# Every second weight unit through a second DMA queue, issued by GpSimd

**Profiler page.** How to read it: one execution, slowest core, us unless ns; L and a number is a source line. 1 busy time by engine, 2 the same in 40 slices (tenths; PEclk the granted TensorE clock), 3 DMA queues, 4 the chain that set the end, 5 groups by cost and what they waited for, 6 DMA issues and landing times.

```text
span 908.5 us, 9545 instructions; the slowest of 8 cores (892.4 to 908.5 us)
## 1 busy us (share of the span) xinstructions
PE 780.7 (86%) x3706; PEld 615.8 (68%) x3706; DVE 666.2 (73%) x522; ACT 600.2 (66%) x561; POOL 12.3 (1%) x14
## 2 busy tenths in 40 slices
PE   7999999998999999999987969899777767666765
PEld 7888888877888788898965646677555444444443
DVE  4856969798998865523277979899777777777775
ACT  5938787896563745543265768999777666566664
POOL 0500000000000000000000000000000000000000
PEclk9999999999999899999977999999999999999999
DMA  8848676689898977999999999999999999999992
GB/s 267 270 144 256 191 243 206 210 237 311 273 328 251 326 256 217 312 338 336 309 338 315 338 340 338 340 303 333 337 339 335 343 339 339 335 343 339 339 323 63
DMA packets 37884, 265.71 MB, mean 292 GB/s; under 512 B 4240, under 2 KB 4496, under 8 KB 5904
## 3 DMA queue, kind: packets, MB, share of 16 engines
q1 hardware_dynamic: 37552, 264.58, 89.1%
q10 hardware_dynamic: 288, 0.52, 0.2%
HBM read 264.56 MB, written 0.52 MB: 292 GB/s over the span
## 4 chain that ended last, share of the span: by engine, by line
PE 43%; DMA 32%; ACT 11%; DVE 10%; issue 4%; SPq 0%; ACTq 0%; DVEq 0%
DMA raw<-w_dn 19%; DVE w_lo L731 9%; ACT w_hi L483 8%; PE bank L1159 8%; PE bank L1027 7%; PE bank L1029 7%; PE bank L1028 7%; DMA raw<-w_up 7%; PE bank L1160 7%; PE bank L1087 3%; DMA raw<-w_ga 2%; DMA raw<-w_ik 2%; DMA raw<-w_gb 2%; PE bank L1177 2%; PE bank L1077 1%
## 5 line engine op out<-in xcount | busy, mean ns | idle before, releaser
L731 DVE TENSOR_TENSOR w_lo<-raw,w_hi 128x2048 fp32r<-128x2048 f32 x227 | 508.2, 2253 | 153.2 <-ACT w_hi L483 151.3
L483 ACT CAST w_hi<-raw 128x2048 fp32r<-128x2048 f32 x227 | 423.8, 1876 | 169.6 <-DMA raw<-w_dn 68.3
L1159 PE MATMUL bank<-w_hi,hid 128*128 128x512 f32 x256 | 107.2, 419 | 60.3 <-DVE w_lo L731 60.1
L1159 PE MATMUL bank<-w_hi,u 128*128 128x512 f32 x256 | 107.8, 421 | 26.2 <-DVE w_lo L731 24.9
L1159 PEld LDWEIGHTS bank<-w_hi,hid 128*128 128x128 f32 x256 | 48.0, 187 | 96.5 <-DVE w_lo L731 88.1
L1160 PE MATMUL bank<-w_lo,u 128*128 128x512 f32 x256 | 100.6, 393 | 0.0
L1160 PE MATMUL bank<-w_lo,hid 128*128 128x512 f32 x256 | 100.6, 393 | 0.0
L1159 PE MATMUL bank<-w_hi,u_with_own 128*128 128x512 f32 (+1 forms) x240 | 96.4, 404 | 3.1 <-DVE w_lo L731 3.1
L1160 PE MATMUL bank<-w_lo,u_with_own 128*128 128x512 f32 (+1 forms) x240 | 93.8, 394 | 0.0
L1159 PEld LDWEIGHTS bank<-w_hi,u 128*128 128x128 f32 x256 | 48.0, 188 | 54.6 <-DVE w_lo L731 45.6
L1027 PE MATMUL bank<-u_with_own,w_hi 128*128 128x512 f32 x144 | 56.9, 395 | 0.0
(11 more groups left out here) (183 smaller groups left out, 993.3 us busy)
## 6 DMA issues: line engine op xcount, KB each, us to landing
raw<-w_up SPq DMA_DIRECT2D x64, 1024.0 KB, 19.6
raw<-w_dn SPq DMA_DIRECT2D x63, 1024.0 KB, 34.1
raw<-w_ga SPq DMA_DIRECT2D x16, 1024.0 KB, 9.4
raw<-w_gb SPq DMA_DIRECT2D x16, 1024.0 KB, 10.2
raw<-w_wo SPq DMA_DIRECT2D x16, 1024.0 KB, 15.0
raw<-w_rg SPq DMA_DIRECT2D x8, 1024.0 KB, 9.8
raw<-w_rx SPq DMA_DIRECT2D x8, 1024.0 KB, 9.7
raw<-w_iq SPq DMA_DIRECT2D x8, 1024.0 KB, 7.4
```

Source lines behind the costliest of these rows:

```text
L483: A.copy(w_hi[HI_PLACE[n][0]][:, 0:width(n)], raw[slot][:, 0:width(n)]).then_inc(hi_ready, 1)
L731: V.tensor_tensor(w_lo[slot][:, 0:w], raw[slot][:, 0:w], w_hi[HI_PLACE[n][0]][:, 0:w].bitcast(F32), ALU.subtract).then_inc(lo_ready, 1)
L1159: T.matmul(dst[:, 0:cols], a[:, k], wh[:, kk], start=k == 0, stop=False)
```

**Old kernel.**

| | before |
|---|---|
| device time, median of 3 runs | 912.94 us (912.65 to 917.44) |
| the profiled execution: its time, its span | 910.43 us, 908.5 us |
| TensorE matmul busy | 780.7 us (86%) |
| VectorE busy | 666.2 us (73%) |
| ScalarE busy | 600.2 us (66%) |
| GpSimd busy | 12.3 us (1%) |
| queue of SyncE, its share of the 16 DMA engines | 264.58 MB, 89.1% |
| mean rate over the span | 292 GB/s |
| chain that ended last, by engine | PE 43%, DMA 32%, ACT 11%, DVE 10% |

**Reference program.**

```python
u = rms_norm(h, norm_mix_g[l])
proj = u @ w_in[l]                      # 2048 x (5*1024 + 1024 + 64 + 16 + 2*2048)
xc = causal_depthwise_conv(rx, conv_w[l], conv_b[l])
ya = rg_lru(xc, ...) * jax.nn.gelu(rgate)
yb = dsa_sparse_attention(q, k, v, iq, ik, iw, slopes)   # top-128 keys of an indexer
mixed = (jax.nn.sigmoid(gate_a) * (ya @ w_branch_rnn[l])
         + jax.nn.sigmoid(gate_b) * (yb @ w_branch_attn[l]))
h = h + mixed @ w_out[l]
u = rms_norm(h, norm_mlp_g[l])
h = h + jnp.square(jax.nn.relu(u @ w_mlp_up[l])) @ w_mlp_down[l]
return rms_norm(h, norm_final_g)
```

**Modification.** The list of units and the places stay. From unit 7 to unit 245, each unit of odd number is now issued by GpSimd in place of SyncE, with the same wait for its place. These loads count on semaphores of their own (`pool_in`, one per place). Who waits for a unit counts the earlier units of the same place and the same issuer. The loads of `h` and `g_fin`, which hang behind a certain unit on SyncE, move to the next unit of even number where that unit is now GpSimd's.

```diff
+H_AFTER, G_AFTER = (n + n % 2 for n in (LAST_UNIT["wo", 3], LAST_UNIT["up", D_FF // WIDE // 2]))
...
+    pool_in = [sem(f"pool_in{r}") for r in range(len(RAW_PLACES))]
...
+    def by_pool(n):
+
+        return n % 2 == 1 and 6 < n < END - 2
+
+    def landed(eng, n):
+
+        slot = RAW_PLACE[n][0]
+        count = len([m for m in range(n + 1) if RAW_PLACE[m][0] == slot and by_pool(m) == by_pool(n)])
+        eng.wait_ge((pool_in if by_pool(n) else raw_in)[slot], 16 * count)
...
         for n, (kind, i, part) in enumerate(UNITS):
+            if by_pool(n):
+                continue
             slot = RAW_PLACE[n][0]
             place_free(sp, n, RAW_PLACE)
...
-            if n == LAST_UNIT["wo", 3]:
+            if n == H_AFTER:
...
-            if n == LAST_UNIT["up", D_FF // WIDE // 2]:
+            if n == G_AFTER:
...
         for v in (iq_hi, iq_lo):
             pool.memset(v[:].bitcast(F32), 0.0).then_inc(zeroed, 1)
+        for n, (kind, i, part) in enumerate(UNITS):
+            if by_pool(n):
+                slot = RAW_PLACE[n][0]
+                place_free(pool, n, RAW_PLACE)
+                pool.dma_start(raw[slot][:, 0:width(n)], dram["w_" + kind][i, part]).then_inc(pool_in[slot], 16)
...
-            act.wait_ge(raw_in[slot], 16 * (use + 1))
+            landed(act, n)
...
-                pe.wait_ge(raw_in[slot], 16 * (use + 1))
+                landed(pe, n)
```

**Estimate beforehand.** The prediction took TensorE and the ring of places to bound the kernel before about 470 us, and the DMA engines after. It summed 913 + 2 (`ga` and `gb` waits) + 0 (last 425 us) = 915 us, 80% between 906 and 931 us.

**Outcome.** The edit cost 1.1% of the run time.

The change made the kernel slower: 921.81 us against 912.14 us (medians of 20 runs each), ratio 1.0111 with a 95% interval of 1.0093 to 1.013. The ratio leaves out runs in which the cores of one die had a lower clock.

A forecast was written before the change was run, and what follows sets the result against it.

The forecast's parts named there:

- +2 us: In `ga` and `gb`: a third of ScalarE's 23 landing waits grow by 1 us; 2 to 8 us less slack, taken as +2.
- Behind 470 us the DMA engines bound the kernel: From about 470 us the 16 DMA engines are always busy; same rate and gain 0 expected, perhaps 1% (4 us) either way.
- The end is unharmed: At the end the last units are all SyncE's; the last bytes come when the sum of bytes is through.
- Of two loads in flight the earlier lands later: Two loads in flight share the engines; the earlier lands up to 3.1 us later, costing nothing where many loads are queued.
- GpSimd's issue is a little slower: In `ga` and `gb`, GpSimd's slightly slower issue was counted within the 2 to 8 us, less the slack of others.
- Likeliest within 0.5%: Whole kernel: a time within 0.5% of the kernel before, chance 0.42, the largest of three cases.
- slower by over 0.5%: Whole kernel: a time more than 0.5% above the kernel before, chance 0.36.
- The way to a faster kernel: Last 425 us: packets of two queues overlap, raising the rate 1.5%, about 907 us; faster by over 0.5% had 0.22.

**Why the prediction was right in its range and wrong in its likeliest case.**

The main cause of the slower time: two queues share the DMA engines, so in the first 340 us, where at most five loads are in flight and each is needed soon, the units needed first land later, and ScalarE, which rounds them in order, stands still. A unit that is issued at 71 us took 12.3 us to land instead of 9.7 (mean of the cores), while the last of the five loads issued around it landed as before, after 10.6 us. TensorE ended its units 2.9 us late by unit 16, 6.6 us by unit 35 and 8.6 us by unit 75, and 8.6 us at the last unit (0.6 us of it from before the first load of GpSimd's); the median went from 912.14 to 921.81 us. With each unit of the first half loaded by both queues, its even partitions by one and its odd ones by the other, so that the order is kept, the kernel took 0.34% more (0.16 to 0.53), in place of 0.78% (0.49 to 1.07) with whole units split over the queues there.

The range, 906 to 931 us, held the time by its width: the sum had one cost, +2 us, where 9.7 us were measured.

- *Behind 470 us the DMA engines bound the kernel, so a second queue changes nothing there.* Right. The rate was 331 and 336 GB/s there, against 331 and 328 before, and with the split only in this stretch the ratio was 0.9996 (0.9976 to 1.0015). The Trainium skill, page "DMA: Bandwidth & Descriptors", section "Issuing engines are not separate DMA queues", says that loads started by any engine run on the same 16 engines and interleave; these rates agree.
- *The end is unharmed, since the last units are all SyncE's.* Right for the change: the delay was 9.5 us at unit 245 and 8.6 us at unit 249. How little that may be taken for granted was shown when GpSimd issued all units but the last three: SyncE's last units then landed ahead of seven to eight older ones and the kernel took 1.1% more; with the last three on GpSimd too it was 0.33%.
- *Of two loads in flight the earlier lands later, by up to the 3.1 us of its partner.* Right, and the mechanism of most of the loss; some 0.3 points of the 1.1 may have another cause, which no run found. It was 2.6 us in the mean of the cores (12.3 against 9.7) and 4.0 on core 2. The Trainium skill, page "DMA: Bandwidth & Descriptors", section "Queues, rings and completion order", says that each DMA engine goes round its queues in turn; the 12.3 us against 9.7 us agree.
- *Its price is +2 us, in the `ga` and `gb` stage.* This is the step that failed, by a term that was left out. In that stage the delay grew from 6.6 to 8.6 us, the 2 us forecast. But 6.0 of the 8.6 us were made before it (from 0.6 us at unit 10 to 6.6 at unit 35), in the first 195 us, which the sum put at nothing without looking there: the share of the DMA engines is low there, 0.71 over 182 us, but the loads come in bursts of four or five, and ScalarE has the recurrence's work between the casts. On core 2 a landing 4.2 us late then moved all that stood behind it on ScalarE by 4.25 us, and TensorE waited 2.32 us at unit 16 and ran most of the matmuls behind that wait in 0.63 us instead of 0.39. For the 2 us in `ga` and `gb` the agreement is in the number alone: ScalarE's waits there, which the sum priced, hardly grew (43.8 us against 42.5), and with all units of that stretch on GpSimd, in order, the delay grew there too, by 1.8 us in the run in which SyncE kept the last three units, and by 0.8 us in the one in which it kept none.
- *GpSimd's issue is a little slower.* It was 0.53 us against 0.33 us. With everything from unit 7 on issued by GpSimd, the end too, the kernel took 0.33% more (0.13 to 0.53), and what GpSimd's queue costs by itself is within that.
- *Likeliest within 0.5%, with a chance of 0.42.* Wrong, by the missing term: 915 us were forecast, 921.8 us measured. What came, slower by over 0.5%, had 0.36. The way to a faster kernel, a rate that two queues raise by 1.5%, did not happen.

Not foreseen either: not all cores pay. Two of eight ended at 899.5 us (on them unit 13, the one that took 12.3 us in the mean, took 11.0 and 10.1 us), and the slowest core, which sets the time, went up by 12.5 us in the profiled runs, the mean by 8.5.

**What to carry to other kernels.**

Splitting a stream of loads over two queues is not free even when the engines have room: it delays the loads that are needed first by the share of those behind them. Where users take the loads in order, keep one queue; if two must serve, split each load (0.34% here) and not the stream (0.78%). Look for the price in the stretches where few loads are in flight and the users have work in program order between them, and not only where the DMA share is high; and leave no load on a second, empty queue that isn't due before those already waiting in the first.

**What the runs showed of the hardware.**

- A load issued by GpSimd holds it for 0.53 us, with 10 to 11 loads in flight too, while SyncE, with the whole stream in `dn`, was held for a median of 2.64 us per load (0.33 us at least). That cost nothing: with half the stream SyncE's median is 0.33 us, and the rate is the same. The two queues moved the weights at the same rate: with everything from unit 7 on GpSimd the window from 470 to 662 us has 333 GB/s, against 331.
- Two queues at work on one unit are not slow if both spread over all partitions: with even and odd partitions, up to `ba`, the ratio was 1.0034. With partitions 0 to 63 on one and 64 to 127 on the other, from unit 7 to the end, the kernel took 1091 us instead of 905. At the last unit of `ba` TensorE was 1.1 us late with even and odd partitions, and 40.5 us with the halves. Even and odd partitions were not tried in `wo`, `up` and `dn`.
- On core 2 of the changed kernel units land in pairs in `dn`, the later one of GpSimd's some 4 us ahead of the one of SyncE's that is used first. TensorE then works in bursts, and the granted clock there was 0.94, against 1.00 on the same core before. ScalarE's timeline shows the pairs:

```profile
763.57 3.70 ACT L502 CAST w_hi<-raw 128x2048 fp32r<-128x2048 f32 x2 [2.28 <-DMA raw<-w_dn]
...
770.97 3.70 ACT L502 CAST w_hi<-raw 128x2048 fp32r<-128x2048 f32 x2 [3.21 <-DMA raw<-w_dn]
```

  The matmuls of `w_hi` on `hid` took 443 ns in the mean instead of 419. The weights came at the same rate, and with the split only in `wo`, `up` and `dn` the kernel lost nothing (0.9996).
